# Attention's projection tiles in another order, prompt keys ahead of the last page sums, a page group on another queue

**Profile.** The page is one execution under the profiler, slowest core; times in us unless marked ns, Lnnn a source line. Parts: engine busy times, 40 slices in busy tenths (PEclk is TensorE's granted clock), DMA queues, the critical chain, the costliest instruction groups (busy, mean ns, idle before and its releaser), DMA issues. The chain is left out here.

```text
span 1061.0 us, 15018 instructions
## 1 busy us (share of the span) xinstructions
PE 1002.3 (94%) x5207; PEld 626.2 (59%) x5207; DVE 489.0 (46%) x1423; ACT 334.2 (32%) x874; POOL 186.5 (18%) x201
## 2 busy tenths in 40 slices
PE   8999999899999999989999987979999999998997
PEld 6888776688744444433678865445874444443366
DVE  1869898782531111101479896671152111110146
ACT  3211688920351111101241013662045111110134
POOL 0000005330130000000245542441112000000033
PEclk9999999999999999999999996999989999999999
DMA  9844688769669999999837995949966999999975
GB/s 328 289 148 167 175 270 276 244 228 401 255 266 428 425 429 425 427 426 426 342 134 261 385 342 178 333 143 361 424 257 248 424 427 426 427 425 426 429 305 212
DMA packets 89985, 343.32 MB, mean 324 GB/s; under 512 B 15826, under 2 KB 53714, under 8 KB 72978
## 3 DMA queue, kind: packets, MB, share of 16 engines
q1 hardware_dynamic: 79914, 319.58, 77.5%
q10 hardware_dynamic: 7688, 18.39, 4.7%
q0 software_dynamic: 2304, 4.33, 1.2%
HBM read 331.66 MB, written 23.04 MB: 334 GB/s over the span
## 5 line engine op out<-in xcount | busy, mean ns | idle before, releaser
L1517 DVE TENSOR_TENSOR gates_and_hidden<-bank,silu_gate 128x512 f32<-128x512 f32 x16 | 11.1, 691 | 318.0 <-PE bank L1166 318.0
L547 PE MATMUL ss<-xT,expert_ring 128*128 128x264 f32 x384 | 92.4, 402 | 4.3 <-DMA expert_ring<-in_ssd_w_in 4.2
L1166 PE MATMUL bank<-expert_ring,x_packed 128*64 128x512 f32 x384 | 86.8, 596 | 7.4 <-DMA expert_ring<-in_moe_w_up 7.4
L1188 PE MATMUL bank<-expert_ring,gates_and_hidden 128*64 128x512 f32 x384 | 85.0, 595 | 1.4 <-ACT gates_and_hidden L1337 1.4
L547 PEld LDWEIGHTS ss<-xT,expert_ring 128*128 128x128 f32 x384 | 75.0, 198 | 18.7 <-DMA xT<-in_xT 4.2
L1147 PE MATMUL bank<-expert_ring,x_packed 128*64 128x512 f32 x384 | 84.5, 593 | 0.0
L1376 POOL DMA_INDIRECT x_rows_packed<-x_rows,slot_token_int x16 | 16.4, 1023 | 338.3 <-DVE gates_and_hidden L1480 294.7
L1510 DVE TENSOR_TENSOR acc<-acc,bank 128x264 f32<-128x264 f32 x128 | 55.0, 429 | 38.9 <-PE bank L1203 37.3
L1759 PE MATMUL bank<-xT,expert_ring 128*128 128x264 f32 (+1 forms) x324 | 72.5, 386 | 0.3 <-PEq L1000 0.3
L1759 PEld LDWEIGHTS bank<-xT,expert_ring 128*128 128x128 f32 (+1 forms) x324 | 60.3, 187 | 12.4 <-issue 1.0
L1203 PE MATMUL bank<-gates_and_hidden,y_slots 128*128 128x264 f32 x256 | 60.6, 388 | 3.8 <-issue 2.4
(11 more groups left out here) (417 smaller groups left out, 1760.4 us busy)
## 6 DMA issues: line engine op xcount, KB each, us to landing
expert_ring<-in_moe_w_down SPq DMA_DIRECT2D x24, 2048.0 KB, 21.9
expert_ring<-in_moe_w_gate SPq DMA_DIRECT2D x24, 2048.0 KB, 18.2
expert_ring<-in_moe_w_up SPq DMA_DIRECT2D x20, 2048.0 KB, 22.6
expert_ring<-in_ssd_w_in SPq DMA_DIRECT2D x9, 2048.0 KB, 8.0
expert_ring<-in_cmp_pages SPq DMA_DIRECT2D x40, 256.0 KB, 4.5
expert_ring_b<-in_moe_w_gate SPq DMA_DIRECT2D x4, 2048.0 KB, 20.2
expert_ring_c<-in_moe_w_gate SPq DMA_DIRECT2D x4, 2048.0 KB, 24.7
expert_ring<-in_moe_w_up SPq DMA_DIRECT2D x8, 1024.0 KB, 6.7
```

The lines of the kernel that those rows point to most:

```text
L547: last = mm(pt[m % 4][:, 0:T], wc[:, k, ((m - 1) % 4) * P:((m - 1) % 4 + 1) * P], xT[:, k, :], start=k == 0, stop=k == KD - 1)
L1166: last = mm(hb[1][s * CAP:(s + 1) * CAP, :], xg[:, k, s * CAP:(s + 1) * CAP], unit(6 * i + 2 + s)[:, k * FF:(k + 1) * FF], start=k == 0, s ...
L1188: last = mm(ob[2 + a][s * CAP:(s + 1) * CAP, :], ht[:, k, s * CAP:(s + 1) * CAP], unit(6 * i + 4 + s)[:, o:o + 512], start=k == 0, stop=k ...
```

**Old kernel.**

| what | before |
| --- | --- |
| time, median of 3 (lowest to highest) | 1065.74 us (1064.29 to 1072.47) |
| span of the profiled execution | 1061.0 us |
| TensorE busy | 1002.3 us, 94% |
| VectorE busy | 489.0 us, 46% |
| ScalarE busy | 334.2 us, 32% |
| GpSimd busy | 186.5 us, 18% |
| HBM traffic over the span | 334 GB/s |

**Reference program.**

```python
def nsa_sample(h, kv_pool, page_table, win_cache, w_in, pos_w, w_out, slopes):
    q, kv4, kvw, gates = nsa_project(h, w_in)          # q, k/v cmp, k/v sel, k/v win, gates
    past_cmp = kv_pool[page_table, :, 0:2]             # 8 samples x 8 pages
    kc, vc = nsa_compress(cmp_rows, pos_w)             # weighted sum over blocks of 64 rows
    ...                                                # selected pages and window of 512
    o = nsa_attend(q, gates, q_pos, kc, vc, gather_sel, kw, vw, w_pos, slopes)
    return o.reshape(bsz, t, -1) @ w_out, kv4, win_rows[:, t:]

def nsa_attend(...):
    p_c = masked_softmax(q @ kc - slope * dist_c)      # compressed blocks
    p_s = masked_softmax(q @ ks - slope * dist_s)      # selected blocks
    p_w = masked_softmax(q @ kw - slope * dist_w)      # window
    return gates[0] * (p_c @ vc) + gates[1] * (p_s @ vs) + gates[2] * (p_w @ vw)
```

**Modification.**

- The projected tiles come in another order: queries, compressed keys and values, selected and window keys, then the gates, then selected and window values. The first pair's scores stand behind the gates' tile, the compressed scores and the transposes of the gates two tiles later. The weights' columns are put in that order on the host, and the gates' weights are loaded by SyncE with the small constants.
- VectorE makes the prompt's compressed keys between the sixth and the seventh batch's page sums, and sums the eighth batch's pages behind the first two softmax units.
- SyncE issues page group 1, behind one more reading of page numbers; ScalarE no longer does. Groups 2 and 3, 7 and 8 exchange their buffers, and so do the two halves of the output weights and the expert weights that follow in those buffers.

```diff
                     def _(sp):
-                        load_unit(sp, L, 3 * L, unit(3 * L))
+                        load_unit(sp, L, 0, unit(0))
...
             kv_buf = [ring[:, 0, n * CH:(n + 1) * CH] for n in range(3)] + chunk[0:2]
-            KV_SLOT = (1, 2, 0, 3, 4, 1, 2, 0, 3, 4, 1, 2)
+            KV_SLOT = (1, 2, 3, 0, 4, 1, 2, 3, 0, 4, 1, 2)
...
             NT = KD + KVT + 1
-            nchunk = (NT + 3) // 4
+            GATES, nchunk = KD + 8, (KD + KVT) // 4
+            KV_TILE = (K_CMP, K_CMP + 1, V_CMP, V_CMP + 1, K_SEL, K_SEL + 1, K_WIN, K_WIN + 1, V_SEL, V_SEL + 1, V_WIN, V_WIN + 1)
+            tile_bank = lambda m: m % 8 if m < GATES else 4 + m % 4
...
                     for dst, n in ((dm, "dist_masked"), (cbias, "cmp_bias"), (cmask, "cmp_mask"), (biasd, "bias_dec"), (biasw, "bias_win"), (cbd, "bias_cmp"),
-                                   (g4, "same_group"), (idx, "block_idx"), (mb, "batch_mask"), (gmask, "gate_mask"), (gsel, "gate_sel")):
+                                   (g4, "same_group"), (idx, "block_idx"), (mb, "batch_mask"), (gmask, "gate_mask"), (gsel, "gate_sel"),
+                                   (wgates, "nsa_w_gates")):
                         sp.dma_start(dst[:], I[n]).then_inc(ld_nc, 16)
...
                     load_kv(sp, 4, page)
-                    sp.wait_ge(c_used, 8)
+                    read_odd(0)
+                    sp.wait_ge(c_used, 7)
+                    load_kv(sp, 1, page)
+                    sp.wait_ge(tile_done, d0 + NT)
                     load_kv(sp, 2, page)
                     read_odd(1)
-                    sp.wait_ge(tile_done, d0 + 20)
+                    sp.wait_ge(c_used, 8)
                     load_kv(sp, 3, page)
                     for j in range(5, 12):
-                        if j in (9, 10):
-                            read_odd(j - 9)
+                        if j == 9:
+                            read_odd(0)
+                        if j == 10:
+                            read_odd(1)
                         sp.wait_ge(kv_used, j - 4)
                         load_kv(sp, j, page)
                         if j == 8:
                             sp.wait_ge(tile_taken, t0 + NT)
                             store(sp, O["kv"], kvT[:])
                     sp.wait_ge(kv_used, 8)
-                    sp.dma_start(kv_buf[0], I["nsa_w_out"][0]).then_inc(ld_wo[0], 16)
+                    sp.dma_start(kv_buf[3], I["nsa_w_out"][0]).then_inc(ld_wo[0], 16)
                     sp.wait_ge(kv_used, 9)
-                    sp.dma_start(kv_buf[3], I["nsa_w_out"][1]).then_inc(ld_wo[1], 16)
+                    sp.dma_start(kv_buf[0], I["nsa_w_out"][1]).then_inc(ld_wo[1], 16)
                     sp.wait_ge(kv_used, 10)
                     load_unit(sp, 1, 4, kv_buf[4])
...
                     sp.wait_ge(o_done, od0 + 4)
-                    load_unit(sp, 1, 0, kv_buf[0])
+                    load_unit(sp, 1, 3, kv_buf[3])
                 @block.gpsimd
...
                 @block.tensor
                 def _(pe):
                     tr, mm = nc.tensor.transpose, nc.tensor.matmul
-                    for m in range(NT):
-                        c, s = m // 4, (m // 4) % 2
-                        if m % 4 == 0:
+                    def tile(m):
+                        n = m - (m > GATES)
+                        c, s = n // 4, (n // 4) % 2
+                        if m == GATES:
+                            pe.wait_ge(ld_nc, 16 * 12)
+                        elif n % 4 == 0:
                             pe.wait_ge(ld_chunk[s], n_base[s] + 16 * (c // 2 + 1))
                         if m >= 8:
-                            pe.wait_ge(tile_taken, t0 + m - 7)
-                        M = P if m < NT - 1 else 3 * AH
-                        wc = (chunk[s][:, 0:KD * 512] if m < NT - 1 else wgates).rearrange("p (k n) -> p k n", k=KD)
+                            pe.wait_ge(tile_taken, t0 + m - (7 if m < GATES else 3))
+                        M = P if m != GATES else 3 * AH
+                        wc = (chunk[s][:, 0:KD * 512] if m != GATES else wgates).rearrange("p (k n) -> p k n", k=KD)
+                        at = (n % 4) * P if m != GATES else 0
                         for k in range(AHEAD if m == 0 else 0, KD):
-                            last = mm(pb[m % 8][0:M, 0:T], wc[:, k, (m % 4) * P:(m % 4) * P + M], xT[:, k, :], start=k == 0, stop=k == KD - 1, skip_group_check=m == 0)
+                            last = mm(pb[tile_bank(m)][0:M, 0:T], wc[:, k, at:at + M], xT[:, k, :], start=k == 0, stop=k == KD - 1, skip_group_check=m == 0)
                         last.then_inc(tile_done, 1)
...
                         if u >= 2:
                             pe.wait_ge(pts_ok, u - 1)
                         elif u == 0:
+                            pe.wait_ge(cexp_in, 1)
+                        else:
                             pe.wait_ge(vtok_ok, 2)
                         for a in range(3):
...
                         t, a, s = j % 2, j // 2, KV_SLOT[j]
                         if j == 0:
                             pe.wait_ge(q_ok, 1)
-                            pe.wait_ge(gtok_ok, 1)
+                            pe.wait_ge(tile_taken, t0 + NT)
                         if j == 1:
...
                                 last = tr(dp[1][:, (2 * t + p) * P:(2 * t + p + 1) * P], od[:, t * 256 + p * P:t * 256 + (p + 1) * P], ident[:])
                         last.then_inc(o_turned, 1)
-                    pe.wait_ge(tile_taken, t0 + NT - 3)
-                    score(0)
-                    vt = (V_SEL, V_SEL + 1, V_WIN, V_WIN + 1)
-                    pe.wait_ge(tile_taken, t0 + NT - 1)
-                    for q in range(QT):
+                    def cmp_scores():
+                        pe.wait_ge(kc_ok, 2)
+                        csv = pt[2][:, 0:QT * AH * 4].rearrange("p (x f r n) -> p x f r n", x=4, f=2, r=4)
+                        for i in range(KD):
+                            for q in range(QT):
+                                last = mm(csv[:, 2 * q + i // 4, :, i % 4, :], qT[:, i, q * P:(q + 1) * P], kcx[:, i // 4].rearrange("p f n -> p (f n)"), start=True, stop=True)
+                        last.then_inc(csc, 1)
+                    def turn_gates():
+                        pe.wait_ge(tile_taken, t0 + GATES + 1)
+                        for q in range(QT):
+                            last = tr(pt[3][:, q * 48:(q + 1) * 48], gT_[:, q * P:(q + 1) * P], ident[0:48, 0:48])
+                        last.then_inc(pre_tr, 1)
+                    def turn_new_values():
+                        vt = (V_SEL, V_SEL + 1, V_WIN, V_WIN + 1)
+                        pe.wait_ge(tile_taken, t0 + NT)
+                        pe.wait_ge(gtok_ok, 1)
+                        for q in range(QT):
+                            for a, t in enumerate(vt):
+                                last = tr(pt[4 - q][:, a * P:(a + 1) * P], kvT[:, t, q * P:(q + 1) * P], ident[:])
+                            last.then_inc(pre_tr, 1)
                         for a, t in enumerate(vt):
-                            last = tr(pt[2 + q][:, a * P:(a + 1) * P], kvT[:, t, q * P:(q + 1) * P], ident[:])
+                            last = tr(dp[1][0:DB, a * P:(a + 1) * P], kvT[:, t, SEQ:T], ident[:])
                         last.then_inc(pre_tr, 1)
...
+                    def turn_cmp_prompt():
+                        for i in range(KD):
+                            if i == 4:
+                                pe.wait_ge(vnew_ok, 1)
+                            last = tr((pt[5], dp[1])[i // 4][0:64, (i % 4) * P:(i % 4 + 1) * P], vx[:, i * 64:(i + 1) * 64], ident[:])
+                        last.then_inc(pre_tr, 1)
+                    for m in range(NT):
+                        tile(m)
+                        if m == GATES:
+                            score(0)
+                        elif m == GATES + 2:
+                            cmp_scores()
+                            turn_gates()
                     score(1)
+                    turn_new_values()
+                    turn_cmp_prompt()
                     for pair in range(NU // 2):
...
                             pe.wait_ge(o_dec, 1)
                         if m >= 4:
                             pe.wait_ge(o_taken, ot0 + m - 3)
-                        wc = kv_buf[3 * (m // 4)].rearrange("p (k n) -> p k n", k=KD)
+                        wc = kv_buf[3 - 3 * (m // 4)].rearrange("p (k n) -> p k n", k=KD)
                         for k in range(KD):
...
                             page[n] = page_number(act, n)
                         act.wait_ge(c_used, b - 2)
                         load_cmp(act, b, page)
-                    for n in range(NPG, NPG + 4):
-                        page[n] = page_number(act, n)
                     for m in range(NT):
                         if m in (4, 8, 12):
                             load_batch({4: 3, 8: 5, 12: 7}[m])
```

(91 more changed lines are left out.)

**Outcome.** The edit cost 0.75% of the run time.

| | before | changed |
| --- | --- | --- |
| median of 18 runs each (lowest to highest) | 1064.29 us (1057.5 to 1072.47) | 1073.05 us (1065.38 to 1076.7) |
| ratio, with its 95% interval | 1 | 1.0075 (1.0055 to 1.0094) |
| span of the profiled execution | 1061.0 us | 1071.5 us |

The changed kernel is slower by 0.75%. The profiled executions lie 10.5 us apart, the medians 8.8 us. VectorE's first page multiply starts at 555.69 and 555.65 us in the two traces, so attention begins at the same time, and from the output projection to the end both take 319.2 us; the whole difference is made between.

The account below looks back on a forecast made before the run. No single engine was taken as full; SyncE's later queue was to eat the 6 us early gain and delay the output projection about 5.7 us: 1065.7 + 5, likeliest 1070.5 us, 8 times in 10 between 1061 and 1080.

Parts of the forecast that it names:

- a queue that comes late: SyncE's queue: one more group (8 us) and reading (10 us), started 8.2 us sooner, put everything behind some 10 us later.
- no net loss ahead of the fourth key group: Before that group's matmuls: about 6 us gained by moving scores, eaten when its issue ends near 671 instead of 661.3.
- The queue would be about 10 us late at the output weights: End of SyncE's attention chain: output weights issued near 734 instead of 724.07 us.
- The output weights, landing 13.5 us after issue, would hold the output projection 5.7 us: Output projection start: weights arrive at 747.5 where TensorE wanted them at 741.80, less what the measured landing holds of contention.
- The scores put between the projection tiles would let the pairs start about 6 us earlier: After the projection: first and compressed scores move between tiles, gaining their length; VectorE's last page sums limit the gain.
- The fourth key group would eat that early start: Fourth key group on SyncE's queue: its issue ends near 671 instead of 661.3 and takes the early gain.
- The expert weights have slack and the delay goes through: Behind the output projection: expert weights have slack, so its late start reaches the end, 1065.7 + 5.
- Much slower, 1081 us, if the clock falls at the fourth key group: TensorE's clock falls waiting there and value groups come late: another 10 us lost; slower by over 1% had chance 0.20.
- faster, 1060 us, if page numbers are read in less time: SyncE's readings take less time than the gaps suggest, so the 6 us early gain stays.
- the 10 us in the sum: SyncE's queue: the time assumed for the one added reading of page numbers.

**Why the prediction was right on the time, and which steps missed.**

The forecast was 1070.5 us, 0.5% slower, by a queue that comes late; measured were 1073.05 us and 0.75%, with an interval of 0.55 to 0.94%. The main cause is the one that it named: **SyncE has one page group and one reading of page numbers more to do ahead of everything that attention's samples still need, and its chain already ran without a gap from 635 us to the output weights.** Group 1 moved to SyncE alone made the kernel before slower by 1.28% (interval 0.61 to 1.95%), and the changed kernel with one reading of sixteen page numbers left out (a group then fetches other pages, as many bytes) was back at 1.0012 of the time before (0.9978 to 1.0047).

That the forecast came so near is in part luck. Its sum had no net loss ahead of the fourth key group and 5.7 us behind it; in the traces the changed kernel was 6.2 us late at that group and lost 4.2 us behind it, at the last value groups. Step by step:

- *The queue would be about 10 us late at the output weights.* Right in kind, too small. The queue's stretch from the first page group to the output weights grew from 108.2 to 120.7 us, 12.5 us. With the queue's part alone it grew by 9.2 us. Of the other 3.3 us SyncE waited 2.2 for the last projection tile, which the late compressed keys held up; with the keys on time the stretch was 117.7 us. The whole queue also began 2.9 us later than before in this trace (618.85 for 615.91). The reading that now fills the free gap takes from 630.11 to 639.04, 8.9 us for sixteen numbers; for the one ahead of the value groups before, the prediction had 11.3 us. The Trainium skill, page DMA: Bandwidth & Descriptors, section Latency and other measured facts, has a floor of about 600 ns for a `tensor_load`; the traces are near it, with 0.56 to 0.73 us a number.
- *The output weights, landing 13.5 us after issue, would hold the output projection 5.7 us.* This wait did not come. The first half was issued at 739.53 and took 11.2 us to land, so it was there at 750.7, ahead of the output projection at 752.25. Other transfers held TensorE: it waited 1.78 and 2.44 us for the last two value groups, which the same queue issues just ahead of the weights. The median landing of the two halves was sized right, 13.4 us.
- *The scores put between the projection tiles would let the pairs start about 6 us earlier.* This step failed. They started 5.8 us later (657.91 for 652.13), 2.9 us of it because pages landed later in this execution. The rest of the early start was lost because the keys for those scores were made at the very time when GpSimd multiplies pages, and took VectorE 13.2 us instead of 4.5: four multiplies of 0.42 us became 2.57 us each. TensorE waited 4.03 us for the keys, its granted clock from 620 to 640 us was 0.78 of full, part at the lower of its two levels, 1.2 GHz (before the change it was 0.79 there and 0.62 from 640 to 660, as the prediction assumed, though the rows it named don't show a clock), and the compressed scores took 7.00 us as before; with the keys on time they took 3.63 us. The size of the step was right: in the two kernels where GpSimd waited until the keys were made, the pairs began 6.7 and 5.8 us sooner than before, counted from the start of attention. What the Trainium skill has in SBUF — State Buffer, section Who interferes with whom, is that a VectorE instruction with two inputs in SBUF contends with a GpSimd instruction that reads SBUF, and that the lock on the shared ports is exclusive. The 2.57 us fit that, as a GpSimd multiply took 2.34 us or more and each of VectorE's waited out one.
- *The fourth key group would eat that early start.* The changed kernel had none to eat, and its wait there was 0.72 us; but the group could be used only from 678.75, against 672.57 before. When GpSimd was held back until the keys were made, the pairs began 7.5 us sooner than before, TensorE waited 8.12 us for just this group and began it at 672.91, and the kernel took 1069.3 us, still 0.56% above the one before. So the step is right where there is an early start, and the late keys cost little by themselves while the queue is late: the mended front was worth 0.2% of ratio, within the intervals of both.
- *The expert weights have slack and the delay goes through.* Right: from the output projection to the end both traces take 319.2 us.
- *Much slower, 1081 us, if the clock falls at the fourth key group; faster, 1060 us, if page numbers are read in less time.* The slow clock at the fourth key group did not appear in the changed kernel; it did (3.25 us for 1.92 us of matmuls) where TensorE waited 8.12 us for it. The added reading did take less time than the 10 us in the sum, 8.9, but the early start that this was to save wasn't there.

With the keys on time and the odd samples' page numbers read once instead of four times (other pages, as many transfers) the kernel was 0.37% faster than before (interval 0.05 to 0.69%), and in its trace attention took 6.0 us less than before, as much as the pairs began earlier. Before the change TensorE waited for none of the samples' key and value groups, so a shorter queue alone had nothing to give there. So the new order is worth about 4 us by the medians and 6 us in the one trace once both limits are gone, and it costs time while the queue is late.

Three things aren't settled. How much the late keys cost once the queue is short: no run has the same short queue with and without them. Whether the pages' later landing in the changed kernel's trace is chance: the fifth batch's first multiply began 41.4 to 44.8 us behind the start of attention in the six traces with the new order, 40.8 and 41.8 us in the two without, but the load that the change adds to SyncE in this stretch, the gates' weights, is issued behind this batch, at 599.12 us. And what the waits are worth that the new order brought and no run took away: 4.8 us for VectorE's copy of the new values just ahead of the pairs in each of its six traces, and 2.0 to 4.0 us for ScalarE ahead of the gates' tile.

**What to carry to other kernels.**

Look for the queue that issues without a gap. What is added to it arrives at its last transfer, however idle the engines beside it are, less what fits into a gap: here a group of 8.2 us and a reading of 8.9 us were added, the gap of 8.4 us took about one of them, and the last transfer came 9.2 us later. When work is moved to another time, ask what the neighbour engines do at that time: a multiply that cost 0.42 us beside an idle GpSimd cost 2.57 us beside a busy one. Of two limits on the same stretch, the one that ends last hides the other: here the keys on time gave nothing measurable with a late queue. Change both before giving one up. And count times in a trace from the start of the stage: one profiled execution here seemed 2.5 us slower than the kernel before, while its attention took 6.0 us less.

**What the runs showed of the hardware.**

- Making one instruction of four did not end the collision with GpSimd, it passed it on: the multiply fell from 10.08 to 1.23 us, and four copies of 64x4 elements behind it rose from 0.16 to 2.13 us each (mean). A tensor reduce of 128x1024 elements on VectorE took 1.21 us (1.205 to 1.220, thirty-two of them) whether GpSimd was multiplying or not. The Trainium skill, SBUF — State Buffer, section Who interferes with whom, counts `copy` among what can take the shared pair and `tensor_reduce` on trn2 as what never contends; both agree.
- A register read of a page number by a queue engine costs about as much as issuing a transfer: 8.9 us for sixteen numbers in one place and 11.3 in another, 8.2 to 9.4 us for sixteen transfers of 128 KB.
- The arrival of a compressed page batch differed by 4 us from one profiled execution to another, counted from the start of attention (the fifth batch's first multiply 40.8 to 44.8 us behind it), where the DMA engines were busy all the time (a share of 1.03 to 1.05 from 600 to 620 us). What hangs on it moves with it: SyncE's first page group was issued 2.9 us later in the changed kernel's trace than in that of the kernel before. Attention itself began between 554.9 and 563.7 us of the span, and what follows the output projection's start took 315.8 to 320.1 us, so a span by itself does not tell what an edit in attention did.
